# Weights staged ahead of each stage, the gates' input kept on chip, routing and experts in one block

### Which function is being tuned?

```python
h = rms_norm(x, norm_mix_g)
qa, ka, va, qb, kb, vb, gates = jnp.split(h @ w_in, IN_SPLITS, axis=-1)
ya = swa_sink_attention(qa, ka, va, ...)          # banded, chunks of 64, window 128
# stick-breaking: A[t,s] = sig(z_ts) prod_{s<j<t} (1 - sig(z_tj)), s < t
yb = stick_breaking_attention(qb, kb, vb)         # 8 heads of 64
gate = sigmoid(gates + b_gate)                    # 2 x 1024 channels
x = x + (gate[0] * (ya @ w_proj_a) + gate[1] * (yb @ w_proj_b)) @ w_out
h2 = rms_norm(x, norm_ffn_g)
# top-1 of 4 groups, then top-2 of its 8 experts; 4096 assignments sorted into blocks of 128 rows
row_tok, row_w, block_exp = route(h2)
y = (silu(xr @ w1[e]) * (xr @ w3[e])) @ w2[e]     # for each block, 32 experts, width 512
x = x + segment_sum(y * row_w, row_tok)
```

### What does the change do?

A tile `w_stage` of two weight pieces now lives through the whole program, and with it three pairs of semaphores: the first two weight pieces of the projection, the gates and the merge are loaded into it by the block before; the merge and the experts use it for their rows afterwards. `hT` is split into four chunks; chunk 0 stays on chip into the stick-breaking block, and only chunks 1 to 3 are written to DRAM. The gates now run through 64 items of one gate tile, all 16 tiles for one chunk before the next; the split weights are kept in DRAM (`wg_d`) in the first pass and read back in the other three. The two PSUM accumulators alternate from item to item. The first gate item runs before the first score, and the first head is loaded in two parts. The router's bias and constants are loaded in the merge block. Routing and experts form one block: column counts by matmuls instead of running sums, the 32 assignment columns in four batches of eight, and the first expert's weights rounded and partly split alongside. The norm block holds two input tiles instead of three.

```diff
-def norm_and_values(nc, x, g, ident_d, wv_d, hT_hi, hT_lo, vhl):
+def norm_and_values(nc, x, g, ident_d, wv_d, hT_hi, hT_lo, vhl, stage, next_tiles, next_in):
...
@@ -120,10 +120,11 @@
             load_x(1)
             load_wv(0)
             load_wv(1)
-            load_x(2)
             for q in range(2, KP):
                 sp.wait_ge(wv_split, q - 1)
                 load_wv(q)
+            for t in range(2):
+                sp.dma_start(stage[:, t, :, :], next_tiles[t, :, :, :]).then_inc(next_in[t], 16)
             for n in range(NT):
                 if n + NX < NT:
                     sp.wait_ge(h_ready, n + 1)
...
             def load_w(t):
-                if t:
-                    sp.wait_ge(w_split, t)
-                sp.dma_start(w[:, :, :], w_tiles[t, :, :, :]).then_inc(w_in, 16)
+                sp.wait_ge(w_split, t - 1)
+                sp.dma_start(w[:, t % 2, :, :], w_tiles[t, :, :, :]).then_inc(w_in[t % 2], 16)
...
+                if fill_a(n) == LAST - NC_:
+                    sp.wait_ge(w_split, NTL)
+                    for t in range(2):
+                        sp.dma_start(w[:, t, :, :], next_tiles[t, :, :, :]).then_inc(next_in[t], 16)
                 store_o(n)
...
-                for t in range(NC_):
-                    pool.dma_start(hT_d[b, t, :, :, :], src[:, :, t * TC:(t + 1) * TC].bitcast(F32)).then_inc(kept, 16)
+                for t in range(1, NC_):
+                    pool.wait_ge(mm_done, 9 * b + 3 * t)
+                    pool.dma_start(hT_d[b, t, :, :, :], src[t][:, :, :].bitcast(F32)).then_inc(kept, 16)
             for old in old_sems:
                 nc.gpsimd.sem_clear(old)
...
-            nc.vector.tensor_copy(pair[0:NB, :], tab_hi[0:NB, :]).then_inc(tab_split, 1)
-            nc.vector.tensor_tensor(pair[NB:, :], tab[NB:, :], tab_hi[NB:, :], ALU.subtract).then_inc(tab_split, 1)
-            dve.wait_ge(line_mm, 1)
-            nc.vector.tensor_copy(line[:, :], ps_o[0:8, :, :].rearrange("p c s -> p (c s)")[:, 0:ZP]) \
-                .then_inc(line_read, 1)
+            def tab_steps():
+                dve.wait_ge(tab_in, 64)
+                nc.vector.tensor_copy(tab_hi[:, :], tab[:, :]).then_inc(tab_split, 1)
+                dve.wait_ge(tab_split, 1)
+                nc.vector.tensor_copy(pair[0:NB, :], tab_hi[0:NB, :]).then_inc(tab_split, 1)
+                nc.vector.tensor_tensor(pair[NB:, :], tab[NB:, :], tab_hi[NB:, :], ALU.subtract).then_inc(tab_split, 1)
+                dve.wait_ge(line_mm, 1)
+                nc.vector.tensor_copy(line[:, :], ps_o[0:8, :, :].rearrange("p c s -> p (c s)")[:, 0:ZP]) \
+                    .then_inc(line_read, 1)
 
...
+            unit(0)
             pe.wait_ge(tab_in, 64)
             pe.wait_ge(tab_split, 3)
             nc.tensor.matmul(ps_o[0:8, :, :].rearrange("p c s -> p (c s)")[:, 0:ZP], pair[:, :], oh[:, :],
                              start=True, stop=True).then_inc(line_mm, 1)
-            for m in range(FIRST):
+            for m in range(1, FIRST - 1):
                 unit(m)
             pe.wait_ge(const_in, 128)
             sums(0)
...
     TURN, EVICT, PROD = 3, 4, 8
     NSTEP = 4 * (NQ - 1) + PROD + 1
-    NI, NGRP = NG // 2 * NC_, 16
...
-        w = sb("sb_w", [P, 2, KD, P])
+        hx_hi, hx_lo = sb("sb_hx_hi", [P, 4, TC], F32R), sb("sb_hx_lo", [P, 4, TC], F32R)
         w_hi, w_lo = sb("sb_w_hi", [P, 2, KD, P], F32R), sb("sb_w_lo", [P, 2, KD, P], F32R)
+        stage = sig[:, 4, 0:2 * P].rearrange("p (a s) -> p a s", a=2)
         go = sb("sb_go", [P, 2, TC])
...
+        def h_slot(g):
+            v = g % HSLOTS
+            if v < KP:
+                return h0_hi[:, 2 * v:2 * v + 2, :], h0_lo[:, 2 * v:2 * v + 2, :]
+            return hx_hi[:, 2 * (v - KP):2 * (v - KP) + 2, :], hx_lo[:, 2 * (v - KP):2 * (v - KP) + 2, :]
+
         @block.sync
         def _(sp):
-            def load_head(h):
+            def load_head(h, cols=slice(0, S)):
                 u, t = h % 2, h // 2
                 half = slice(u * HD, (u + 1) * HD)
...
             def load_w(n):
-                sp.dma_start(w[:, :, :, :], wg_tiles[2 * n:2 * n + 2, :, :, :].rearrange("a p k c -> p a k c")) \
-                    .then_inc(w_in, 16)
-
-            def load_h(t, kp):
-                for b, dst in enumerate((h_hi, h_lo)):
-                    sp.dma_start(dst[:, 2 * kp:2 * kp + 2, :].bitcast(F32),
-                                 hT_d[b, t, :, 2 * kp:2 * kp + 2, :]).then_inc(h_in[kp], 16)
+                if n >= 2:
+                    sp.wait_ge(w_split, 2 * n - 2)
+                sp.dma_start(w[:, n % 2, :, :], wg_tiles[n, :, :, :]).then_inc(w_in[n % 2], 16)
+
+            def keep_w(n):
+                sp.wait_ge(w_split, 2 * n + 2)
+                for b, src in enumerate((w_hi, w_lo)):
+                    sp.dma_start(wg_d[b, n, :, :, :], src[:, n % 2, :, :].bitcast(F32)).then_inc(w_kept[n % 2], 16)
+
+            def load_back(it):
+                sp.wait_ge(pair_done, (it - 2) * KP + KP)
+                for v in range(2):
+                    sp.wait_ge(w_kept[v], NG // 2 * 32)
+                for b, dst in enumerate((w_hi, w_lo)):
+                    sp.dma_start(dst[:, it % 2, :, :].bitcast(F32), wg_d[b, it % NG, :, :, :]).then_inc(w_back[it % 2], 16)
+
+            def load_h(g):
+                t, kp = divmod(g, KP)
+                if g >= HSLOTS:
+                    old_t, old_kp = divmod(g - HSLOTS, KP)
+                    sp.wait_ge(pair_done, (old_t * NG + NG - 1) * KP + old_kp + 1)
+                for b, dst in enumerate(h_slot(g)):
+                    sp.dma_start(dst.bitcast(F32), hT_d[b, t, :, 2 * kp:2 * kp + 2, :]).then_inc(h_in[g % HSLOTS], 16)
 
...
             def store_gate(it):
-                p, t = divmod(it, NC_)
-                for tt in range(2):
-                    sp.wait_ge(g_read, 2 * it + 1 + tt)
-                    sp.dma_start(gates[2 * p + tt, :, t * TC:(t + 1) * TC], go[:, tt, :]).then_inc(g_stored, 16)
-
-            sp.dma_start(stage[:, 0, :], neg_ident).then_inc(const_in, 16)
-            sp.dma_start(stage[:, 1, :], mask_d).then_inc(const_in, 16)
-            sp.dma_start(ident[:, :], ident_d).then_inc(const_in, 16)
-            load_head(0)
-            load_w(0)
...
             sp.dma_start(bias[:, :], b_gate).then_inc(bias_in, 16)
-            load_h(0, 1)
+            load_head(0, slice(TC, S))
             load_v(0)
-            load_h(0, 2)
-            load_h(0, 3)
-            sp.wait_ge(w_split, 4)
-            load_w(1)
+            keep_w(0)
+            load_w(2)
+            keep_w(1)
+            load_w(3)
             load_head(1)
             load_v(1)
+            load_h(KP)
+            load_h(KP + 1)
             for j in range(NSTEP + 2):
                 for it in range(NI):
                     if j == item_end(it) + 1:
                         store_gate(it)
-                    for kp in range(KD // 2):
-                        if j == pair_end(it, kp) and it < NI - 1:
-                            sp.wait_ge(pair_done, 4 * it + kp + 1)
-                            load_h((it + 1) % NC_, kp)
-                        if j == pair_end(it, kp) + 1 and it % NC_ == NC_ - 1 and kp == 3 and it // NC_ + 2 < NG // 2:
-                            sp.wait_ge(w_split, (it // NC_ + 2) * 4)
-                            load_w(it // NC_ + 2)
+                    if j == item_end(it) + 2 and it + 2 < NG:
+                        keep_w(it + 2)
+                        if it + 4 < NG:
+                            load_w(it + 4)
+                    if j == item_end(it) and NG <= it + 2 < NI:
+                        load_back(it + 2)
+                for g in range(HSLOTS, NC_ * KP):
+                    t, kp = divmod(g, KP)
+                    if j == (item_end((t - 1) * NG + 6) if kp < 2 else pair_end(t * NG - 1, kp - 2)):
+                        load_h(g)
+                if j == item_end(NG + 2):
+                    sp.wait_ge(w_split, 2 * NG)
+                    for n in range(2):
+                        sp.dma_start(w[:, n, :, :], wp_tiles[n, :, :, :]).then_inc(wp_in[n], 16)
                 for n, q in enumerate(ENDS):
...
             def take_gate(it):
-                p = it // NC_
-                act.wait_ge(pair_done, 4 * it + 4)
-                if it:
-                    act.wait_ge(g_stored, it * 32)
-                for tt in range(2):
-                    nc.scalar.activation(go[:, tt, :], ps_g[:, tt, :], ACT.Sigmoid,
-                                         bias=bias[:, 2 * p + tt:2 * p + tt + 1]).then_inc(g_read, 1)
-
-            def round_w(kp):
-                nc.scalar.copy(w_hi[:, :, 2 * kp:2 * kp + 2, :], w[:, :, 2 * kp:2 * kp + 2, :]).then_inc(w_rounded, 1)
+                n = it % NG
+                if it == 0:
+                    act.wait_ge(bias_in, 16)
+                act.wait_ge(pair_done, KP * it + KP)
+                if it >= 2:
+                    act.wait_ge(g_stored[it % 2], it // 2 * 16)
```

(201 more changed lines are left out.)

408 lines of the change are left out of this document (176 added, 232 removed).

### Where does the old version spend its time?

How to read it: one execution, slowest core, us unless ns; L and a number is a source line. 1 busy time by engine, 2 the same in 40 slices (tenths; PEclk the granted TensorE clock), 3 DMA queues, 4 the chain that set the end, 5 groups by cost and what they waited for, 6 DMA issues and landing times. The chain is left out here.

```text
span 2857.6 us, 41292 instructions
## 1 busy us (share of the span) xinstructions
PE 2641.4 (92%) x13547; PEld 2171.9 (76%) x13548; DVE 1659.9 (58%) x2336; ACT 1488.2 (52%) x2638; POOL 604.8 (21%) x704
## 2 busy tenths in 40 slices
PE   8899899679999999999799999569999999999997
PEld 6687677467777777777679999448788888888886
DVE  4301455356767677777543433468866667766673
ACT  4312767356666666666421221127766667766663
POOL 0010111034434444444100000012221122212111
PEclk9999999789999999999989999759999999999999
DMA  5482343578687678866654443339977779977783
GB/s 175 119 313 90 107 134 123 191 250 256 202 256 245 205 251 273 261 192 196 199 161 131 124 133 113 132 119 353 384 235 231 231 231 320 321 234 232 232 300 81
DMA packets 214416, 595.39 MB, mean 208 GB/s; under 512 B 21400, under 2 KB 72408, under 8 KB 210192
## 3 DMA queue, kind: packets, MB, share of 16 engines
q1 hardware_dynamic: 184416, 487.53, 50.1%
q0 software_dynamic: 29872, 106.17, 13.4%
HBM read 474.67 MB, written 118.95 MB: 208 GB/s over the span
## 5 line engine op out<-in xcount | busy, mean ns | idle before, releaser
L1012 POOL TENSOR_TENSOR sb_sig<-sb_sig,sb_R 128x512 f32<-128x512 f32 (+1 forms) x320 | 340.4, 1064 | 546.2 <-DVE sb_R L968 546.2
L51 PE MATMUL ex_ps_h<-ex_wu_hi,ex_x_hi 128*128 128x512 f32 x816 | 324.8, 398 | 3.5 <-DVE ex_wu_lo L1777 3.5
L53 PE MATMUL ex_ps_h<-ex_wu_hi,ex_x_lo 128*128 128x512 f32 x816 | 320.1, 392 | 0.0
L52 PE MATMUL ex_ps_h<-ex_wu_lo,ex_x_hi 128*128 128x512 f32 x816 | 319.4, 391 | 0.0
L1777 DVE TENSOR_TENSOR ex_wu_lo<-ex_w,ex_wu_hi 128x1024 fp32r<-128x1024 f32 x256 | 294.4, 1219 | 3.0 <-ACT ex_wu_hi L1722 2.6
L968 DVE TENSOR_TENSOR_SCAN sb_R<-sb_z,sb_R,sb_zeros 128x512 f32<-128x512 f32 x192 | 245.6, 1279 | 61.1 <-ACT sb_z L895 60.8
L904 ACT CAST sb_aT_hi<-sb_pst 128x512 fp32r<-128x512 f32 (+1 forms) x320 | 168.3, 526 | 207.3 <-PE sb_pst L1039 205.8
L1782 DVE TENSOR_TENSOR ex_wd_lo<-ex_w,ex_wd_hi 128x1024 fp32r<-128x1024 f32 x200 | 239.6, 1219 | 55.5 <-ACT ex_wd_hi L1729 55.5
L51 PE MATMUL sb_psg<-sb_h_hi,sb_w_hi 128*128 128x512 f32 x512 | 210.5, 411 | 58.6 <-DMA sb_h_lo<-hT_d 29.6
L976 DVE TENSOR_TENSOR sb_aT_lo<-sb_pst,sb_aT_hi 128x512 fp32r<-128x512 f32 (+1 forms) x320 | 192.7, 602 | 114.6 <-ACT sb_aT_hi L904 112.9
L1722 ACT CAST ex_wu_hi<-ex_w 128x1024 fp32r<-128x1024 f32 x256 | 248.7, 1054 | 12.0 <-DMA ex_w<-in_w_exp 12.0
(11 more groups left out here) (250 smaller groups left out, 6208.1 us busy)
## 6 DMA issues: line engine op xcount, KB each, us to landing
ex_w<-in_w_exp SPq DMA_DIRECT2D x384, 512.0 KB, 8.2
sb_h_hi<-hT_d SPq DMA_DIRECT2D x128, 512.0 KB, 4.5
sb_h_lo<-hT_d SPq DMA_DIRECT2D x128, 512.0 KB, 5.7
gates<-sb_go SPq DMA_DIRECT2D x64, 256.0 KB, 4.5
mo_gates<-gates SPq DMA_DIRECT2D x64, 256.0 KB, 3.6
out_x<-mo_rows POOLq DMA_DIRECT2D x17, 512.0 KB, 2.9
h<-mo_rows POOLq DMA_DIRECT2D x17, 512.0 KB, 2.9
nt_x<-in_x SPq DMA_DIRECT2D x16, 512.0 KB, 4.5
```

Source lines behind the costliest of these rows:

```text
L51: nc.tensor.matmul(out, w_hi, x_hi, start=first, stop=False)
L52: nc.tensor.matmul(out, w_hi, x_lo, start=False, stop=False)
L53: return nc.tensor.matmul(out, w_lo, x_hi, start=False, stop=last)
L1012: nc.gpsimd.tensor_tensor(sig[:, j % 5, 0:width], sig[:, j % 5, 0:width], R[:, r, first:first + width], ALU.mult).then_inc(a_done, 1)
```

### How fast was the old version?

| | |
|---|---|
| median of 3 runs | 2847.19 us (2844.99 to 2862.12) |
| the profiled execution | 2859.39 us, span 2857.6 us |
| TensorE busy | 2641.4 us, 92% of the span |
| VectorE, ScalarE, GpSimd busy | 1659.9, 1488.2, 604.8 us |
| DMA | 595.39 MB, 208 GB/s over the span |
| gate input loads from DRAM | 256 of 512 KB, median 4.5 and 5.7 us to landing |
| split of one expert weight piece (VectorE) | 1219 ns |

### What was predicted before the run?

TensorE, busy 92% of the span, was taken to bound the kernel; waits removed summed as 9 + 37 + 27 + 9 + 30 - 2 = 110 us, so about 2737 us, range 2700 to 2780.

### Did it help?

Change in run time: -2.4%.

| | before | after |
|---|---|---|
| median | 2852.27 us (2844.99 to 2862.12, 4 runs) | 2785.36 us (2781.56 to 2787.7, 4 runs) |
| ratio | | 0.9762, 95% interval 0.9726 to 0.9798 |
| the profiled execution | span 2857.6 us | span 2779.7 us |

The kernel became 67 us faster, where 110 were forecast; the range ended at 2780 us.

What follows compares the result with a forecast made beforehand.

Steps and rivals of the forecast that it cites:

- 5 for matmuls no longer run at half clock: Seam from projection to stick-breaking: minus 5 us because matmuls no longer run at half clock, beside minus 32 for idling.
- 9 us of idling left at the seam before the stick-breaking stage: From 530 to 600 us TensorE idled 41 us; about 9 us should stay, so minus 32.
- 64 forecast for the seam and the stage: Minus 37 us before the stick-breaking stage; minus 27 inside it, from gate waits for evictions and h.
- the mechanism by which the prediction feared a slower kernel: SyncE's single queue delays returning weights; 48 items hold TensorE some 5 us each, 240 us lost, 2977 us; slower 0.02.
- 9 us at the merge: Stick-breaking to merge: the 12.4 us wait for the first weights shrinks, minus 9 us.
- 9 us at the first seam: Norm to projection: staged weights replace the 10.5 us wait for the bias table; some rounding and splitting stays, minus 9 us.
- The prediction had put 2 us there: Start of the kernel: fewer input tiles may delay tile 2, plus 2 us.
- Routing was forecast well: Routing to experts: minus 25 us for bias wait, adding and batched loop; minus 5 for earlier weight splits and loads.

### Why was the prediction wrong?

The direction was right, and the size was not: 110 us forecast, 67 measured by the medians and 78 by the two traces. The gain stands in two places. The seam before and the whole of the stick-breaking stage took 849.9 us before and 812.5 after, 37.4 less. From the last router matmul to the first down product of the experts took 102.7 us before and 68.5 after, 34.2 less. Everything else together gave 6 us.

**The main cause of the first part** is that two kinds of wait left TensorE inside the stick-breaking stage: 29.1 us for evictions of the gates' accumulators, now 1.8, and 29.6 us for the normalised input h from DRAM, now none. New waits took much of it back, 16.7 us behind a late gate weight, 16.5 us for weights that return from DRAM and 5.1 us for the scan. So the idle time of TensorE in the stage fell from 58.9 to 40.3 us; its busy time fell by 7.2 us, where the prediction put 5 for matmuls no longer run at half clock, and the granted clock from 530 to 600 us rose from 0.67 to 0.73 of full speed. How much of the 7.2 us is the clock is not shown. **The main cause of the second part** is routing's loop over the 32 assignment columns, which fell from 32 us to 14.

The eviction waits went because the accumulators alternate. With a single accumulator put back in the changed kernel, and an item begun one step later, eviction waits were 56.4 us, of which 14.0 belong to a late weight, the stage took 42.3 us more and the kernel took 2825.96 us, some 37 to 41 us more. That kernel has twice as many items as the one before the change, so its loss is larger than what alternation gained over the old form; the 27 us of waits that went are the nearer measure. Keeping the first chunk of h on chip is worth 17.4 us: with only that undone the kernel took 2798.48 us and not 2781.08. Whether the lower DMA traffic inside the stage, 171 GB/s from 600 to 1300 us where it was 236, gave anything by itself stays open; it was as low with one accumulator, 165 GB/s, and did not save that kernel.

**The step that failed: 9 us of idling left at the seam before the stick-breaking stage.** It was 32 us from 530 to 600 us. The prediction counted what the change takes off the DMA queue ahead of the first score, and not what stands in the queue behind it. SyncE issues 6 MB that are needed much later, the second head, its values and part of the next chunk of h, ahead of the fifth gate weight (the third and fourth go before them). Before the change four items shared a pair of gate weights; now each item of the first pass needs a new one. The load of the fifth weight, issued at 568.9 us, landed at 590.7; ScalarE waited 19.2 us for it, in order, with evictions of the attention behind it, and TensorE stood 16.7 us. With these 6 MB issued later and nothing else changed the kernel took 2763.38 us, 18 to 23 us less, and the stage 20.2 us less. That is most of the 27 us missing here (64 forecast for the seam and the stage, 37.4 measured). The rest is argued from the traces, not tried: the first split of a gate weight stands behind a wait for the constants in VectorE's program, as the timeline of VectorE in the changed kernel shows (idle before in brackets),

```profile
540.12 0.23 DVE L994 CAST sb_nident<-sb_sig 128x128 bf16<-128x128 f32 x1 [8.04 <-DMA sb_ident<-in_ident]
...
540.67 0.69 DVE L1032 TENSOR_TENSOR sb_w_lo<-w_stage,sb_w_hi 128x512 fp32r<-128x512 f32 x1 [0.15 <-issue]
```

though ScalarE had begun rounding at 536.2 us; and weights coming back from DRAM were waited for 16.5 us in four pieces. This last is the mechanism by which the prediction feared a slower kernel at 5 us for each of 48 items; it cost 0.3 us for each.

The DMA engines moved up to 422 GB/s in that backlog. The Trainium skill, in "DMA: Bandwidth & Descriptors", under "Queues, rings and completion order", says that each DMA engine takes the descriptors of a ring in order. The traces agree: a 512 KB load issued behind the others landed after 21.8 us, loads of that size issued into an emptier queue later in the stage in 3.6 to 4.6 (medians), and the third and fourth weights, issued ahead of the 6 MB, were waited for only 0.5 and 2.3 us less once those were moved. The issuing was slow too: single issues of SyncE that stood behind the 6 MB took up to 9.6 us, and 0.3 to 0.8 in an emptier queue. With the 6 MB moved, the fifth weight's load was issued 7 us sooner.

**Second step that failed: 9 us at the merge**, forecast because its first weights now lie on chip when it begins. The wait for the first merge weight's low part was taken for a wait for the weight. It went from 12.4 to 12.3 us, and from the last product to the first merge matmul from 11.8 to 11.5. The timelines of ScalarE and VectorE after the change show what leads there:

```profile
1347.93 1.28 ACT L1272 ACT_TABLE_LOAD   x1 [3.48 <-PEq L786]
1351.51 1.04 ACT L1286 CAST mo_y_hi<-mo_y 128x1024 fp32r<-128x1024 f32 x1 [2.30 <-DMA mo_y<-yaT]
1352.46 1.04 ACT L1276 CAST mo_wp_hi<-w_stage 128x1024 fp32r<-128x1024 f32 x1
```

```profile
1352.59 1.22 DVE L1349 TENSOR_TENSOR mo_y_lo<-mo_y,mo_y_hi 128x1024 fp32r<-128x1024 f32 x1 [7.42 <-ACT mo_y_hi L1286]
1353.73 1.22 DVE L1343 TENSOR_TENSOR mo_wp_lo<-w_stage,mo_wp_hi 128x1024 fp32r<-128x1024 f32 x1
```

The stage switch and the table load end at 1349.2 us; then ScalarE waits 2.3 us for y from DRAM, y is rounded and split, and only then the weight, which had lain on chip throughout. The label named the last instruction to arrive, not the slowest input of the chain that leads to it.

**Third: 9 us at the first seam**, between the values and the projection, were 4.0. The prediction expected the wait for the bias table, 10.5 us, to go and only some rounding and splitting to stay. The table's wait went, the weights were there, and the stage switch, a table load of 1.28 us, rounding and splitting still took 9.3 us from matmul to matmul, where the prediction left 4 of the 13.3 us.

**Staging, the change's headline, gave little or nothing.** With the first weights loaded by the stage that needs them, at all three seams, the kernel took 2788.21 us, 0.9766 of the kernel before; the changed one took 0.9762 and, timed again, 0.9746. That is 1 to 6 us by the ratios and 0.6 by the spans of the traces, within the noise of these runs. At each of the first two seams about 2 us were won; 3.8 were lost at the start, where the staging loads go ahead of the third input tile: the last values matmul starts at 124.3 us with them and at 120.5 without. The prediction had put 2 us there down to holding two input tiles and not three; the size was near (2.9) and the reason wrong, since two tiles without staging end that stage earlier than the kernel before (121.4).

**Routing was forecast well**, 30 us against 34.2. The loop went from 32 us to 14 with batches of 3.5 us (3.7 forecast), and the index table was ready 37.7 us after the last logits and not 64.6. With the columns handled one at a time, in the same merged block, that seam took 8.7 us more in its trace (2789.74 us timed, 0.3 to 5 us more by the ratios), so that batching is about half of the loop's gain. The new form, three VectorE instructions for four and float32r products that VectorE doesn't wait for, is by subtraction the other half. The rest of routing's gain, the bias loaded ahead (5.6 us of waiting before), the counts by matmuls and the weights rounded alongside, was not tried piece by piece.

### What carries over to other kernels?

When a change takes loads off the front of a queue, list what is issued behind them and by when each is needed: a load for much later, issued early on the one queue, makes a small urgent load behind it wait for megabytes, and an engine that waits for it in order stops work that doesn't need it. Before crediting a prefetch with a seam, follow every input of the first instruction of the next stage to where it comes from; the label of the wait names only the last. And where an accumulator is read out between items of filler work, alternate two.

### What was not expected of the hardware?

The 32 one-hot products of 128x192 took TensorE 29.1 us as float32, each in two records of 608 ns. As float32r, still one at a time, each left one record of 528 ns, 16.9 us in all; in batches of eight, one behind another, they took 8.1 us. The granted clock was 0.50, 0.50 and 0.55 of full speed, so all three stand near half clock. A 512 KB load took 3.6 to 4.6 us to land in the quiet part of the stage and 21.8 us in the backlog at 350 to 420 GB/s, nearly five times as long. VectorE's compare of 128x1024 took 1219 ns and the same work in eight instructions of 128x128 at 284 ns each 2272. From these two sizes an estimate of the fixed share is 150 ns for each instruction, with 1.04 ns for each column; batching removes the fixed share. Changing stage cost TensorE 9.3 to 11.5 us from matmul to matmul even where the next stage's first weights lay on chip; at the second seam constants, and at the third y, came in behind the switch.
